# Bounding the number of weight loads in flight on one DMA queue of a streamed decoder step

## The edit

Beyond the first 8 loads of the stream, SP issues load i only once load i-3 of the stream has landed. The wait for a free slot stays ahead of it, and so do the ring of 8 slots, the order of the stream and the sizes. Other transfers that SP issues among them (constants, `xo`, `ln`, residual, outputs) have no such wait of their own.

```diff
 RING = 8
+IN_FLIGHT = 3
 NBUF = 4
 AHEAD = 3
@@
                         wait_low(sp, old)
                     else:
                         sp.wait_ge(half_done, old[1] + 1)
+                if i >= RING:
+
+                    old_slot, old_count = slot_of(STREAM[i - IN_FLIGHT])
+                    sp.wait_ge(raw_loaded[old_slot], old_count)
                 slot, _ = slot_of(s)
                 words = raw[:, slot, :] if k == "h" else raw[:, slot, 0:XH]
                 sp.dma_start(words, d["xp" if k == "x" else "w"][n]).then_inc(raw_loaded[slot], 16)
```

## The computation

```python
def hybrid_layer(x, h0_re, h0_im, conv_buf, w_in, ..., w_glu, w_out_a, conv_w, w_out_c, w_o, ln_g, ln_b):
    proj = jnp.einsum('bld,dn->bln', x, w_in)                       # 2048 -> 10240
    u_a, z_a, b_c, c_c, h_c, z_c, g_a, g_c = jnp.split(proj, SPLIT_POINTS, axis=-1)
    y_a, hr, hi = ssm_branch(u_a, ...)                              # diagonal complex scan, GELU, w_glu
    y_a = (y_a * jax.nn.silu(z_a)) @ w_out_a
    y_c, new_buf = conv_branch(b_c, c_c, h_c, conv_buf, conv_w)
    y_c = (y_c * jax.nn.silu(z_c)) @ w_out_c
    merged = jax.nn.sigmoid(g_a) * y_a + jax.nn.sigmoid(g_c) * y_c
    out = merged @ w_o                                              # 2048 -> 2048
    r = (DN_ALPHA * x + out).astype(jnp.float32)
    ...                                                             # LayerNorm over the row
```

## Where the time went without the edit

| | |
|---|---|
| time, median of 2 runs | 489.76 us (481.77 to 497.74) |
| the profiled execution's own time | 483.74 us |
| its span on the slowest core (core 5) | 481.9 us |
| spans of the 8 cores | 465.8 to 481.9 us |
| busy: PE, PE weight loads, DVE, ACT, POOL | 394.8, 345.3, 219.5, 120.5, 59.8 us |
| moved by DMA | 135.15 MB, mean 280 GB/s |
| chain that ended last, by engine | PE 55%, DMA 23%, issue 10%, DVE 7% |

### Its profile

One profiled execution on the slowest core, in us unless ns is written; L12 is line 12 of the kernel. 1 busy time (PEld: TensorE's weight loads), 2 busy tenths in 40 slices (PEclk: granted clock), 3 DMA queues, 4 the chain that ended last, 5 costly groups with the idle time before them and its releaser, 6 DMA issues.

```text
span 481.9 us, 15217 instructions; the slowest of 8 cores (465.8 to 481.9 us)
## 1 busy us (share of the span) xinstructions
PE 394.8 (82%) x7001; PEld 345.3 (72%) x7001; DVE 219.5 (46%) x421; ACT 120.5 (25%) x154; POOL 59.8 (12%) x119
## 2 busy tenths in 40 slices
PE   3989979699999978886877888886678687889990
PEld 2868878588888878886877778775678677646550
DVE  2653017834211026467166467757410002478876
ACT  3445248612711221100000001000100000366661
POOL 4831760003000640000000000000000000000002
PEclk9999999799999979999799998989998898989996
DMA  7999877869999999999999999999999999999941
GB/s 214 306 313 318 248 223 247 257 173 288 290 303 293 295 293 276 279 266 253 317 336 322 308 258 292 283 272 302 307 253 335 316 335 323 320 330 340 329 152 54
DMA packets 38208, 135.15 MB, mean 280 GB/s; under 512 B 5312, under 2 KB 5824, under 8 KB 37648
## 3 DMA queue, kind: packets, MB, share of 16 engines
q1 hardware_dynamic: 37824, 129.95, 87.8%
q0 software_dynamic: 320, 4.23, 3.0%
HBM read 133.35 MB, written 0.81 MB: 278 GB/s over the span
## 4 chain that ended last, share of the span: by engine, by line
PE 55%; DMA 23%; issue 10%; DVE 7%; ACT 2%; SPq 2%; DVEq 0%; POOL 0%; ACTq 0%
PE ps L679 39%; DMA raw<-in_w 18%; PE ps L534 4%; DMA pw<-pk_dram 4%; PE ps L536 4%; PE ps L535 4%; DVE wl L887 3%; ACT wh L730 2%; PE ps L620 2%; DMA pk_dram<-pkT 1%; SPq L481 1%; PE ps L638 1%; PE ps L648 1%; DVE r_all L1211 1%; PE ps L604 0%
## 5 line engine op out<-in xcount | busy, mean ns | idle before, releaser
L679 PE MATMUL ps<-xo,raw 128*64 128x80 f32 (+1 forms) x4608 | 183.0, 240 | 34.6 <-issue 32.1
L679 PEld LDWEIGHTS ps<-xo,raw 128*64 128x64 f32 x4608 | 175.1, 142 | 42.4 <-issue 41.1
L887 DVE TENSOR_TENSOR wl<-raw,wh 128x1024 fp32r<-128x1024 f32 x48 | 57.9, 1223 | 72.8 <-ACT wh L730 72.3
L730 ACT ACTIVATE wh<-raw 128x1024 fp32r<-128x1024 f32 x48 | 50.4, 1057 | 50.3 <-DMA raw<-in_w 46.6
L534 PE MATMUL ps<-wh,xh 128*128 128x512 f32 x90 | 37.3, 414 | 7.0 <-DVE wl L887 7.0
L1353 POOL TENSOR_TENSOR r_all<-r_all,ln_b 80x512 f32<-80x512 f32 x2 | 3.5, 1744 | 301.0 <-ACT r_all L875 301.0
L536 PE MATMUL ps<-wh,xl 128*128 128x512 f32 x90 | 36.3, 403 | 0.0
L535 PE MATMUL ps<-wl,xh 128*128 128x512 f32 x90 | 36.2, 402 | 0.0
L534 PE MATMUL ps<-wh,mh 128*80 128x512 f32 x64 | 26.3, 412 | 5.0 <-DVE wl L887 4.9
L958 DVE TENSOR_TENSOR wp<-ps,b_sm 128x256 f32<-128x256 f32 x24 | 9.4, 418 | 37.6 <-PE ps L620 37.6
L534 PEld LDWEIGHTS ps<-wh,xh 128*128 128x128 f32 x90 | 17.5, 194 | 11.7 <-DVE wl L887 7.5
(11 more groups left out here) (200 smaller groups left out, 441.3 us busy)
## 6 DMA issues: line engine op xcount, KB each, us to landing
raw<-in_w SPq DMA_DIRECT2D x232, 512.0 KB, 9.0
pw<-pk_dram POOLq DMA_DIRECT2D x2, 2048.0 KB, 15.4
raw<-in_xp SPq DMA_DIRECT2D x8, 384.0 KB, 11.4
xo<-in_xo SPq DMA_DIRECT2D x4, 260.0 KB, 10.3
ln_g<-in_ln SPq DMA_DIRECT2D x1, 640.0 KB, 11.2
ln_b<-in_ln SPq DMA_DIRECT2D x1, 640.0 KB, 15.3
xres<-in_xr SPq DMA_DIRECT2D x1, 640.0 KB, 11.9
out_y<-r_all SPq DMA_DIRECT2D x4, 160.0 KB, 2.3
```

The lines of the kernel that those rows point to most:

```text
L679: ins = pe.matmul(out[at:at + WIDE, :], raw[:, slot, kk * P + at:kk * P + at + WIDE], src[:, first + kk, own], start=first + kk == 0, stop ...
L730: act.activation(high, words, ACT.Copy).then_inc(hi_ready, 1)
L887: tt(low, words, high.bitcast(F32), ALU.subtract).then_inc(lo_ready, 1)
```

## Timing with the edit

The kernel now needs 8.8% more time.

| | before | three in flight |
|---|---|---|
| time, median | 482.41 us (10 runs) | 524.28 us (11 runs) |
| ratio | | 1.088, 95% interval 1.083 to 1.094 |
| span of the profiled execution, slowest core | 481.9 us (core 5) | 518.5 us (core 2) |
| DMA, mean | 280 GB/s | 261 GB/s |

The kernel is 8.8% slower, 42 us. Some executions of a kernel take longer, often at a lower granted clock on one die, and the ratios leave these out: of four in flight three of nine runs are left, and its trace is of a longer one.

The account below looks back on a forecast made before the run. PE, waiting for instruction blocks queued behind loads, was taken to bound 200 to 408 us, then DMA. Gains of 14 us (200 to 400 us) and 4 us (130 to 200 us), less 3 us at the end: 483.7 to 469 us, range 454 to 493.

Parts of the forecast that it names:

- PE, not the loads, sets the pace from 200 to 408 us, and it stops for instruction blocks: From 200 to 408 us PE stops 2 to 3 us after every 128 matmul records, waiting for instructions queued behind loads.
- With three in flight DMA stays saturated and landing falls to 3 x 1.6 = 4.8 us: From 200 to 400 us, landing falls from 7.6 to about 4.8 us and DMA, at 1.60 us a piece, becomes the limit.
- the queue seldom runs dry: Last 30 pieces: three in flight are 4.8 us of work against a shortest landing of 4.3 us, so DMA rarely idles.
- PE's stops nearly go: Instruction blocks come in 4.4 to 5 us; about 116 pieces from 200 to 400 us gain 0.12 us each, 14 us.
- The last 30 pieces lose 3 us: At the DMA-bound end, the engines drift apart with three in flight, which costs 3 us.
- The other side: Blocks not held up, 16 engines unfilled: 0.11 us more over 116 pieces, 0.25 over 30, 504 us; slower by over 2%, 0.21.

Follow-up runs that it names:

- Half pieces: Loads from the 25th place of the stream on bring only the first half of their piece, against the changed kernel (three in flight): 440.08 us, single run.

## Review

### Why the prediction was wrong

**The outcome and its cause.** The prediction was 469 us (454 to 493), the time 524.3 us. Three loads of 512 KB in flight cannot feed the kernel: each takes 6.0 us from issue to landing from 300 to 400 us, so a piece comes every 2.0 us, while the kernel before took one every 1.8 us from 200 to 400 us and one every 1.60 us at the end. That the number in flight is the cause is shown by changing it alone: with two the kernel took 627.6 us, with three 524.3, with four 1.0004 times the time of before (0.9949 to 1.0059), with five 1.0012 times (0.9974 to 1.0051).

**"PE, not the loads, sets the pace from 200 to 408 us, and it stops for instruction blocks": right for the kernel before.** It stopped after most stretches of 128 matmul records with no data wait, 29 times and 50.7 us in all. The rows that the prediction read were among the more regular ones: over the kernel a stop was 1.7 us in the mean and not 2 to 3, some blocks ran on without one, and from 200 to 400 us there were 111 pieces at 1.80 us and not 116 at 1.72. When each load brought only half its bytes, with eight in flight and the same instructions, the stops fell to 9.0 us and the time from 482.9 to 427.8 us. So they do depend on the load traffic. That they are instruction blocks is inferred from counts. 128 matmuls and 128 weight loads are 256 instructions. The page of the kernel before also lists instruction packets (number, MB, share of 16 engines):

```profile
q8 instruction: 55, 0.90, 0.8%
q14 instruction: 9, 0.07, 0.1%
```

55 packets of 16 KB for PE's 14,002 matmul and weight-load records are one for every 255. The 232 waits added to SP raise the second line from 9 to 11 packets and leave the 55 as they are, so the first line fits PE. No trace shows when a packet was fetched.

The Trainium skill, "Runtime: NRT & Kernel Launch", section "Instruction fetch mechanics", says that instructions are refilled in blocks of 16 KiB (256 instructions) and that crossing a block boundary is mostly hidden. The trace agrees with the 256 and with the 16 KiB; here many of the crossings were not hidden, and a stop was 1.7 us in the mean.

**"With three in flight DMA stays saturated and landing falls to 3 x 1.6 = 4.8 us": this step failed.** It took landing to be queueing alone, in proportion to the number of loads ahead. Over the whole kernel the median landing was

| in flight | median landing, us | landing / number, us |
|---|---|---|
| 2 | 4.8 | 2.4 |
| 3 | 5.7 | 1.9 |
| 4 | 6.7 | 1.7 |
| 5 | 7.5 | 1.5 |

The first three points lie on 2.9 + 0.95 us for each load in flight, and five is just below it (7.65), with 4.2 in flight in the mean (7.5 us at one load every 1.77 us from 300 to 400 us). The 2.9 us are the term that the sum lacked: they do not shrink with the queue. Half pieces show nearly the same: with 2.6 of 256 KB in flight in the mean, a load landed after 3.9 us, where this line gives 4.1 and pure proportion 2.5. The Trainium skill, "DMA: Bandwidth & Descriptors", section "Anatomy of one DMA — SWDGE (gpsimd) path", gives a DMA a fixed cost of about 2.0 us beside the bytes, most of it the receipt of the last write. That section is on DMAs issued by GpSimd; these were issued by SP, and 2.9 us was measured under load and across 16 DMA engines, so the two need not be the same thing.

The warning stood in the rows of before. The shortest landing from 300 to 400 us was 4.3 us; the prediction set it against 4.8 us of work and concluded that the queue seldom runs dry. But the shortest is not the usual: with three in flight the median was 6.0 us and the shortest 3.7.

**Two ways in which a short queue costs.** The pages' rows of the SP queue put numbers on it. The queue moved 129.95 MB, of which the weight pieces are 121.6. First the kernel before, then the changed one, then two in flight (packets, MB, share of 16 engines):

```profile
q1 hardware_dynamic: 37824, 129.95, 87.8%
```
```profile
q1 hardware_dynamic: 37824, 129.95, 84.4%
```
```profile
q1 hardware_dynamic: 37824, 129.95, 71.8%
```

The share times the span is the time that the packets of this queue took on an average engine: 87.8% of 481.9 us is 423 us, 84.4% of 518.5 is 438, 71.8% of 625.8 is 449. What is left of the span is 59, 81 and 176 us. So of the 36.6 us of the changed kernel some 22 are engines with no packet of this queue, and some 15 are the same packets taking longer. The split is rough: the kernel before has a second core with a span of 481.9 us, and by its row they are 17 and 20; in the mean of all 8 cores they are 18 and 18.

```profile
q1 hardware_dynamic: 37824, 129.95, 86.7%
```

Why a packet takes longer with fewer loads in flight is open. A DMA share of 0.92 (0.95 before) looks nearly saturated, and yet the rate fell by 11%, from 302 to 269 GB/s.

**"PE's stops nearly go": they did, and the gain did not come.** "issue" fell from 50.7 to 11.7 us, and waits for load data rose from nothing to 60.4 us; one took the other's place. That instruction blocks come sooner with a shorter queue is hardly borne out where PE still sets the pace: with four in flight and 298 GB/s from 300 to 400 us, landing was 6.7 us instead of 7.6, and "issue" 42.7 us (40 in the mean of 8 cores, against 47 before). If a block waited as a load does, 0.9 us at each of 29 stops, 26 us, should have gone. With five in flight "issue" was 52.4 us.

**"The last 30 pieces lose 3 us": right in sign, too small.** Here DMA was the limit already (327 GB/s), and 1.60 us became 1.86 us for a piece, 9 us over 35 pieces.

**The other side was named, and too weakly priced.** "Three in flight don't fill 16 DMA engines; at a landing of 5.5 us, 504 us" is the mechanism that came about; landing was 5.7 to 6.0 us, and the time 20 us more than that. It got a chance of 0.21. (In its sum 1.83 - 1.60 is 0.23 us for a piece of the end and not 0.25, which changes nothing.) Its other half, that queued loads do not hold up the instruction blocks, stays open: with half the load bytes PE's stops nearly went, but with the same bytes and four loads in flight they hardly fell.

**Not tried.** What the 2.9 us consist of: a latency common to all 16 engines, or engines that drift apart, so that the last of them sets the landing. No run here tells them apart.

### What to carry to other kernels

A cap of k transfers in flight allows one transfer every L(k)/k, and L does not fall in proportion to k: it has a part that stays, here 2.9 us beside 0.95 us for each 512 KB. Compare L(k)/k with the pace at which the kernel takes its data in each stage, before counting on anything that a shorter queue should speed up. The mean in flight of before (landing divided by spacing, here 4.4 from 300 to 400 us) is a fair first mark: a cap of five cost nothing, one of four nothing beyond 0.6%, three cost 8.8%, two 30% (one run).

### What the runs showed of the hardware that was not expected

PE's stops at the boundaries of 256 instructions depend on the DMA traffic: at 302 GB/s (300 to 400 us) they were 1.7 us each in the mean and 50.7 us in all, at 192 GB/s (200 to 300 us) they were nearly gone (9.0 us in the whole kernel), although the instructions were the same. Halving the load bytes, in the same 37,824 packets, was worth 55 us (482.9 to 427.8 us). By the issues of the loads, some 36 of them came between the 86th and the 197th piece, where the kernel before hardly waited for a load (at most 3.8 us on any core). Whether the bytes or the size of a packet matter was not separated.

The share of busy DMA engines hardly shows that the queue is too short: from 300 to 400 us it was 0.92 at 269 GB/s with three loads in flight, and 0.95 at 302 GB/s with up to eight.
